# A decoder layer on one core: the sample rows' projection in four column groups, compression's first loads on two queues, and the state rows copied one stage later

## The chip, the core and the metric

The kernel runs on one core of a Trainium2 chip. Its five engines are TensorE (PE), VectorE (DVE), ScalarE (ACT), GpSimd (POOL) and SyncE (SP); SP, ACT and POOL also issue DMAs, each on a queue of its own. The metric is the device time of one execution in microseconds (us); the kernel before has a median of 2557.69 over three runs (2557.21 to 2561.19).

## The reference

One layer of a decoder takes 1024 rows of a prompt and 8 sample rows (one new token of each of 8 sequences with 4096 tokens in a paged cache). Eight heads do sparse attention over compressed, selected and windowed keys ("NSA"), eight do stick-breaking attention. Cut to what matters here:

```python
def project(xn, pos, w_in, g_q, g_k):            # for 1024 prompt rows and for 8 sample rows
    p = xn @ w_in                                 # 1024 x 2840
    q, kv, gates, sb = ...                        # slices of the columns of p
    q = rope(rms_norm(q, g_q), pos)               # 8 heads of 64
    k = rope(rms_norm(kv[:, :, :, 0], g_k[:, None, :]), pos)   # 3 branches x 2 heads
    ...
def compress(rows, w1, w2, pe):                   # blocks of 32 rows, stride 16
    return gelu((rows[idx] + pe) @ w1) @ w2
def sb_attend(q, q_pos, k, v, k_pos):             # stick breaking, q·k over all cached pages
    z = einsum('bthd,bshd->bhts', q, k) * HEAD_DIM ** -0.5
    suffix = cumsum(log_1m, reverse=True) - log_1m
    a = where(mask, exp(log_sigmoid(z) + suffix), 0)
    return a @ v
window_sample = concat([s_win, win_s], axis=1)[:, 1:]          # state rows moved by one
```

Behind these come the output projection and a SwiGLU block. All arrays are 32-bit floats.

## The kernel before, in words

The stages run one after another, each in a block of its own with one program per engine: `project` (0 to 446 us), `compress` (to 782.7), `attend_new` (to some 916: the sample rows' sparse attention), `attend_prompt` (to some 1700: the prompt's heads, and the sample rows' values of the stick-breaking heads), then `mix_out` and `swiglu`.

**Projection (`project`, line 105).** There are nine row tiles: tile 0 holds the 8 sample rows, tiles 1 to 8 hold 128 prompt rows each. The 2840 columns are cut into six pieces `COLS`, five of 512 and one of 280; a piece of a tile is 8 matmuls (one per 128 of the inner dimension, line 382), accumulated in one of four PSUM banks `pp`. All of `w_in` (11.6 MB) stays in SBUF, loaded piece by piece by SP. Tiles run one after another, pieces in order. Beside the products TensorE turns x of the next tile (`x_transposes`, before piece 4) and the heads of the tile before (`head_transposes`, four groups, before pieces 4 and 5) into two banks `pt`. ScalarE squares x for its norm (`square`), copies each finished piece out of PSUM with the norm's factor (line 303, `proj_saved`), squares and roots the heads' sums, rounds the turned heads to `turned_hi` (`round_turned`, behind its copies of pieces 3 and 4) and stores rows. VectorE saves the turned x (`save_xT`), norms and rotates the heads (`rotate`, which ends in `roped`), and saves what rounding left over (`save_turned`, `turned_lo`).

In the same time the stick-breaking scores of the 8 sample rows are taken over 256 pages of the cache. For each page SP loads 256 KB into one of `KR` = 6 buffers (`key_page`), GpSimd multiplies it by the sample's query (`multiply`, line 234) into one of `PR` = 4 buffers, and VectorE sums it by heads (`reduce`, line 391). So GpSimd is at most four pages ahead of VectorE and SP six ahead of GpSimd. Where VectorE sums pages is written out by hand: `PAGES[n]` gives for tile n how many pages stand in each gap between its other work, eight of them inside `rotate`. For tile 0 that is 8 pages, for each of the other tiles 31. SP's queue holds, in order: x and weights, the page table, 16 loads of head constants (`gqk`, `rot`), then the key pages, with the x of tile n+2 behind the first group of tile n's pages. The first key page waits until the sample's query has been stored (`sbq_stored`), which needs piece 0 of tile 0 alone.

**Compression (`compress`, line 482).** SP loads position rows, eight pieces of prompt rows, the page table, the weights and then a share of the cache pages; GpSimd and ScalarE load the other shares. ScalarE's program (`first`, line 825) begins with the wait for the page table. TensorE turns page rows and multiplies them by the weights.

**The sample rows' sparse attention (`attend_new`, line 1354).** SP and GpSimd load the forced blocks, GpSimd then issues the copy of the state rows (4 MB from DRAM to DRAM, and 8 KB behind it), and once the selected block numbers are known (`ids_set`) SP, GpSimd and ScalarE gather the selected blocks, each its share (`gather`, line 1433: 64 by SP, 80 by GpSimd). SP waits for the copy at the end of the stage (`outs_stored`).

**The prompt's attention (`attend_prompt`, line 843).** GpSimd first loads a head (`load_head(1, 1)`) and then takes part in every step of the loop over heads; SP loads value pages of the cache all through.

## Time and profile before

| | |
|---|---|
| median of three runs | 2557.69 us (2557.21 to 2561.19) |
| the profiled execution | 2565.99 us, of which the span is 2564.4 us |
| TensorE busy, matmuls | 2274.3 us (89% of the span) |
| TensorE busy, weight loads beside them | 1856.0 us (72%) |
| VectorE busy | 1213.3 us (47%) |
| ScalarE busy | 798.7 us (31%) |
| GpSimd busy | 712.9 us (28%) |
| TensorE's mean granted clock | 0.926 of full speed |

The profile is one execution of the program, taken by the hardware profiler; its times are microseconds, and durations of single instructions are read from it. "Busy" counts instructions that work, not those that wait or issue DMAs. A row's idle time is that of the engine just before the instruction, followed by what ended it. TensorE's matmuls are pipelined and their ends modelled, and weight loads overlap them. The granted clock is the share of full speed that the chip gave TensorE: 1.00 is 2.4 GHz, 0.50 is 1.2 GHz, and a value between them is a mix over the stretch.

### The profile page before, as it was taken

To read this page: it belongs to the slowest core of one execution; us is meant where nothing else is said; L and a number is where in the kernel's file an instruction comes from. 1 tells how busy PE (TensorE), PEld (TensorE's weight loads), DVE (VectorE), ACT (ScalarE), POOL (GpSimd) and SP (SyncE) were. 2 spreads that over 40 slices of the span, in tenths; PEclk is the share of its full clock that TensorE was granted. 3 is DMA by queue.
4 is the path that set the end of the run, shared out by engine and by line. 5 is a ranking of instruction groups with operands and counts; after the bars stand their busy time and mean duration, and the time that the engine had idled before them with its cause. 6 is when DMAs were issued, how large, how long until landed. Compare 5 with 4: busy or idle time off the path is not lost. (4 is left out here: it accounts for less than half of the span.)

```text
span 2564.4 us, 44988 instructions
## 1 busy us (share of the span) xinstructions
PE 2274.3 (89%) x13982; PEld 1856.0 (72%) x13982; DVE 1213.3 (47%) x1851; ACT 798.7 (31%) x1362; POOL 712.9 (28%) x780
## 2 busy tenths in 40 slices
PE   8999994798886768899899889697999999999998
PEld 2444442698883457677766677486999999999998
DVE  1778775233333246566566666663111111145554
ACT  2122221233330035545455555322111111133332
POOL 1998985565523512122122211000000000000000
PEclk9999997599998879878789999898999999999999
DMA  7688886644448463555265523322111111122200
GB/s 261 204 263 266 253 260 207 148 123 115 113 99 245 89 168 105 145 139 138 80 165 145 136 92 99 110 81 91 46 49 45 45 49 45 46 74 75 73 32 26
DMA packets 322185, 317.03 MB, mean 124 GB/s; under 512 B 132354, under 2 KB 230060, under 8 KB 321668
## 3 DMA queue, kind: packets, MB, share of 16 engines
q1 hardware_dynamic: 255124, 240.17, 31.6%
q0 software_dynamic: 18448, 46.72, 7.5%
q10 hardware_dynamic: 48432, 27.93, 3.9%
q8 instruction: 88, 1.44, 0.2%
q14 instruction: 93, 0.76, 0.1%
HBM read 283.00 MB, written 36.44 MB: 125 GB/s over the span
## 5 line engine op out<-in xcount | busy, mean ns | idle before, releaser
L234 POOL TENSOR_TENSOR key_products<-key_pages,sb_q_rows 128x512 f32<-128x512 f32 x256 | 341.0, 1373 | 83.4 <-DMA key_pages<-in_cache_sb_kv 54.9
L382 PE MATMUL pp<-w_in_sb,xT_sb 128*128 128x512 f32 (+3 forms) x864 | 357.8, 575 | 6.3 <-DMA w_in_sb<-in_w_in 6.3
L2084 PE MATMUL pg<-h_turned_hi,w_gu_hi 128*128 128x344 f32 x1056 | 338.2, 320 | 9.9 <-DVE h_turned_lo L2132 9.9
L2086 PE MATMUL pg<-h_turned_hi,w_gu_lo 128*128 128x344 f32 x1056 | 338.1, 320 | 0.0
L2085 PE MATMUL pg<-h_turned_lo,w_gu_hi 128*128 128x344 f32 x1056 | 337.9, 320 | 0.0
L382 PEld LDWEIGHTS pp<-w_in_sb,xT_sb 128*128 128x128 f32 (+1 forms) x864 | 157.5, 184 | 197.4 <-issue 190.2
L2195 POOL DMA_DIRECT2D out_y_prompt<-y_rows x32 | 17.5, 546 | 905.3 <-DVE y_rows L2253 905.3
L1012 POOL TENSOR_SCALAR late<-late 128x128 f32<-128x128 f32 (+3 forms) x64 | 105.3, 1645 | 525.5 <-DVE late L1259 525.4
L2127 DVE TENSOR_TENSOR w_gu_lo<-late,w_gu_hi 128x512 fp32r<-128x512 f32 x88 | 60.9, 692 | 401.9 <-ACT w_gu_hi L2097 401.9
L2213 PE MATMUL py<-w_down_hi,act_hi 128*128 128x256 f32 x704 | 202.6, 288 | 16.6 <-DVE w_down_lo L2270 16.6
L2084 PEld LDWEIGHTS pg<-h_turned_hi,w_gu_hi 128*128 128x128 f32 x1056 | 199.4, 189 | 10.3 <-issue 9.7
L2215 PE MATMUL py<-w_down_hi,act_lo 128*128 128x256 f32 x704 | 202.0, 287 | 0.0
L2214 PE MATMUL py<-w_down_lo,act_hi 128*128 128x256 f32 x704 | 202.0, 287 | 0.0
L2086 PEld LDWEIGHTS pg<-h_turned_hi,w_gu_lo 128*128 128x128 f32 x1056 | 199.4, 189 | 0.0
L543 POOL DMA_DIRECT2D late<-in_cache_nsa_kv x256 | 156.8, 617 | 152.3 <-issue 152.0
L2085 PEld LDWEIGHTS pg<-h_turned_lo,w_gu_hi 128*128 128x128 f32 x1056 | 199.1, 189 | 0.0
L391 DVE TENSOR_REDUCE z_all<-key_products 128x8 f32<-128x512 f32 x256 | 168.5, 681 | 63.5 <-POOL key_products L234 63.4
L2097 ACT ACTIVATE w_gu_hi<-late 128x512 fp32r<-128x512 f32 x88 | 55.7, 633 | 416.1 <-PE pg L2086 410.0
L1255 DVE TENSOR_REDUCE minus_max<-scores 128x1 f32<-128x63 f32 (+4 forms) x192 | 104.1, 542 | 169.8 <-PE scores L1052 150.0
L686 PE MATMUL ph_c<-rows_turned_hi,w_cmp_hi 128*128 128x256 f32 (+1 forms) x544 | 171.0, 314 | 6.2 <-DVE rows_turned_lo L740 6.2
L740 DVE TENSOR_TENSOR rows_turned_lo<-px_c,rows_turned_hi 128x512 fp32r<-128x512 f32 x132 | 90.9, 691 | 173.0 <-ACT rows_turned_hi L800 173.0
L2265 DVE TENSOR_TENSOR act_lo<-swiglu_act,act_hi 128x1408 fp32r<-128x1408 f32 (+1 forms) x72 | 105.9, 1471 | 139.1 <-ACT act_hi L2237 139.1
(297 smaller groups left out, 4757.2 us busy)
## 6 DMA issues: line engine op xcount, KB each, us to landing
key_pages<-in_cache_sb_kv SPq DMA_DIRECT2D x256, 256.0 KB, 3.1
late<-in_cache_sb_kv SPq DMA_DIRECT2D x256, 256.0 KB, 3.0
late<-in_w_gate_up SPq DMA_DIRECT2D x88, 256.0 KB, 2.9
late<-in_cache_nsa_kv POOLq DMA_DIRECT2D x256, 64.0 KB, 2.6
late<-in_cache_nsa_kv SPq DMA_DIRECT2D x256, 64.0 KB, 2.5
late<-in_w_down SPq DMA_DIRECT2D x4, 2816.0 KB, 11.1
w_in_sb<-in_w_in SPq DMA_DIRECT2D x5, 2048.0 KB, 17.3
scratch_T_hi<-turned_hi ACTq DMA_DIRECT2D x8, 896.0 KB
```

Of the source, the lines that this page charges most:

```text
L234: eng.tensor_tensor(prod[:, m % PR], kr[:, m % KR], qb[:, b % 2], ALU.mult).then_inc(multiplied, 1)
L382: mm = eng.matmul(pp[0:R, m % 4, 0:b - a], xT[:, u, k, 0:R], w[:, k, a:b], start=(k == 0), stop=(k == KT - 1))
L391: eng.tensor_reduce(zd[:, b, :, NPAGE - 1 - p], prod[:, m % PR].rearrange("p (h d) -> p h d", h=NH), AX.X, ALU.add).then_inc(reduced, 1)
L543: eng.dma_start(pg[half:half + 64, h, i // 2, :, r, :], rows).then_inc(rows_loaded[who][h], 16)
L686: eng.matmul(out, w1_hi[:, kk, half, j, :], hi, start=(m == 0), stop=False)
L2084: eng.matmul(pg[:, e, c, 0:CW], w_hi[:, h, j, :], hT_hi[:, k, cols], start=k == 0, stop=False)
L2085: eng.matmul(pg[:, e, c, 0:CW], w_hi[:, h, j, :], hT_lo[:, k, cols], start=False, stop=False)
L2086: mm = eng.matmul(pg[:, e, c, 0:CW], w_lo[:, h, j, :], hT_hi[:, k, cols], start=False, stop=k == KT - 1)
L2213: eng.matmul(out, a_hi[:, h, j, :], wd_hi[:, f, :], start=f == 0, stop=False)
L2214: eng.matmul(out, a_hi[:, h, j, :], wd_lo[:, f, :], start=False, stop=False)
L2215: mm = eng.matmul(out, a_lo[:, h, j, :], wd_hi[:, f, :], start=False, stop=f == NF - 1)
L2265: eng.tensor_tensor(lo, src, hi.bitcast(F32), ALU.subtract).then_inc(a_lo_done, 1)
```

## The change

**In `project`:** the sample's eight matmuls of a piece go to four groups of PE columns: matmul k writes PSUM rows 32·(k mod 4) and up, so each group sums two of the eight, and VectorE adds the four groups (`sum_sample`: a copy and three additions of 8x512 with a drain before each addition) into `proj_sb`, from where ScalarE scales it. Pieces of tiles 0 and 1 alternate (`at` gives the new order of products). Weight pieces 0, 1, 2 are loaded first, with x of tile 1 behind piece 0; pieces 3, 4, 5 are issued behind key pages 2, 5 and 8. The 16 loads of constants go to GpSimd's queue. x of tile 2 is issued behind key page 10, x of tile n from 3 on behind the first page of group 1 of tile n-1. `PAGES` has a fifth entry (pages behind `rotate`) and new numbers; the head's squares stand behind piece 3, not behind piece 5; heads of the tile before are turned before pieces 1 and 2 (tile 2: 2 and 3), and ScalarE rounds them behind its copies of the same pieces. The orders of ScalarE and VectorE are written out anew.

**In `compress`:** position rows and prompt rows go from SP's queue to ScalarE's, ahead of its wait for the table.

**In `attend_new` and `attend_prompt`:** the copy of the state rows goes to GpSimd's queue in `attend_prompt`, behind `load_head(1, 1)`; SP waits for it at the end of that stage.

```diff
-        PAGES = [(0, 0, 0, 8)] + [(8, 7, 8, 8)] * TILES
+        PAGES = [(4, 6, 6, 8, 2), (0, 0, 0, 8, 4), (4, 0, 0, 8, 6)] + [(6, 6, 6, 8, 6)] * (TILES - 3)
+        PAGES.append((8, 7, 8, 8, NPG - sum(map(sum, PAGES)) - 31))
+        at = lambda n, c: 2 * c + n if n < 2 else 6 * n + c
 @block.sync
-                for c, (a, b) in enumerate(COLS):
-                    eng.dma_start(w[:, :, a:b], wv[:, :, a:b]).then_inc(w_loaded[c], 16)
-                    if c == 2:
-                        load(1)
+                load_w(0)
+                load(1)
                 eng.dma_start(table[:, :], ...)
-                ...                                    # 16 loads of gqk and rot
+                load_w(1)
+                load_w(2)
                 eng.wait_ge(table_loaded, 16)
                 eng.wait_ge(sbq_stored, 16)
-                ...                                    # pages by tile, load(n + 2) behind pages(n, 0)
+                for m in range(NPG):
+                    key_page(m)
+                    if m in (2, 5, 8):
+                        load_w(m // 3 + 3)
+                    for n in range(2, NTILE):
+                        if m == (10 if n == 2 else FIRST[n - 1][1]):
+                            load(n)
 @block.gpsimd
+                ...                                    # the 16 loads of gqk and rot
                 for m in range(NPG):
                     multiply(m)
 @block.scalar
+                square(0)
+                save(0, 0)
+                square(1)
+                save(1, 0)
+                for c in range(1, 6):
+                    save(0, c)                         # of tile 0: waits for summed, reads proj_sb
+                    save(1, c)
+                    if c == 3:
+                        square_heads(0)
+                        root_heads(0)
+                square(2)
+                square_heads(1)
+                store_rows(0)
+                root_heads(1)
+                for n in range(2, NTILE):
+                    if n + 1 < NTILE:
+                        square(n + 1)
+                    for c in range(6):
+                        save(n, c)
+                        if n == 2:
+                            ...                        # rounds heads of tile 1 at c = 2, 3; stores
+                        else:
+                            if c in (1, 2):
+                                round_turned(n - 1, (0, 1) if c == 1 else (2, 3))
+                            if c == 4:
+                                store_rows(n - 1)
+                        if c == 3:
+                            square_heads(n)
+                            root_heads(n)
+                        if c == 5:
+                            store_turned(n - 1)
 @block.tensor
                 def head_transposes(n, groups):
                     eng.wait_ge(roped, n + 1)
+                    eng.wait_ge(proj_saved, at(n, 4) + 1)
+                def product(n, c):
+                    ...
+                        if n == 0:
+                            r0 = 32 * (k % 4)
+                            mm = eng.matmul(pp[r0:r0 + NB, m % 4, 0:b - a], xTs[:, k, :], w[:, k, a:b], start=k < 4, stop=k >= 4)
+                x_transposes(0)
+                for c in range(6):
+                    product(0, c)
+                    if c == 0:
+                        x_transposes(1)
+                    if c == 5:
+                        x_transposes(2)
+                    product(1, c)
+                for n in range(2, NTILE):
+                    for c in range(6):
+                        if n == 2:
+                            if c == 0:
+                                head_transposes(0, range(4))
+                            if c in (2, 3):
+                                head_transposes(1, (0, 1) if c == 2 else (2, 3))
+                        elif c in (1, 2):
+                            head_transposes(n - 1, (0, 1) if c == 1 else (2, 3))
                         if c == 4 and n + 1 < NTILE:
                             x_transposes(n + 1)
+                        product(n, c)
 @block.vector
+                def sum_sample(c):
+                    (a, b), bank = COLS[c], at(0, c) % 4
+                    out = pj[0:NB, 0, a:b]
+                    eng.wait_ge(proj_done, at(0, c) + 1)
+                    eng.tensor_copy(out, pp[0:NB, bank, 0:b - a])
+                    for r in range(1, 4):
+                        eng.drain()
+                        ins = eng.tensor_tensor(out, pp[32 * r:32 * r + NB, bank, 0:b - a], out, ALU.add)
+                    ins.then_inc(summed, 1)
+                save_xT(0); row_rstd(0); sum_sample(0); save_xT(1); row_rstd(1); sum_sample(1)
+                reduce_all(0, 0); sum_sample(2); reduce_all(0, 1); sum_sample(3)
+                reduce_all(0, 2); sum_sample(4); rotate(0); sum_sample(5); save_xT(2)
+                reduce_all(0, 4); save_turned(0, range(4)); rotate(1); save_turned(1, (0, 1))
+                reduce_all(1, 4); save_turned(1, (2, 3)); reduce_all(2, 0); save_xT(3)
+                rotate(2); reduce_all(2, 4)
+                for n in range(3, NTILE):
+                    reduce_all(n, 0); save_turned(n - 1, (0, 1))
+                    reduce_all(n, 1); save_turned(n - 1, (2, 3)); reduce_all(n, 2)
+                    if n + 1 < NTILE:
+                        save_xT(n + 1)
+                    rotate(n)
+                    reduce_all(n, 4)
 compress, @block.sync to first() on ScalarE
-                for kk, s in enumerate("kv"):
-                    eng.dma_start(pe[:, kk, :], ...).then_inc(pe_loaded, 16)
-                for k in range(4):
-                    for r in range(2):
-                        eng.dma_start(pg[:, 3, k, :, r, :], rows).then_inc(prompt_loaded, 16)
                 def first():
+                    ...                                # the same ten loads
                     eng.wait_ge(table_ready, 16)
 attend_new, @block.gpsimd, to attend_prompt, @block.gpsimd
-                eng.dma_start(io["win_s_out"][:, 0:WINDOW - 1, :], io["state"][:, 1:WINDOW, :]).then_inc(outs_stored, 16)
-                eng.dma_start(io["win_s_out"][:, WINDOW - 1, :], io["win_new"]).then_inc(outs_stored, 16)
                 load_head(1, 1)
+                eng.dma_start(io["win_s_out"][:, 0:WINDOW - 1, :], io["state"][:, 1:WINDOW, :]).then_inc(state_stored, 16)
+                eng.dma_start(io["win_s_out"][:, WINDOW - 1, :], io["win_new"]).then_inc(state_stored, 16)
```

## Rows read from the trace of the kernel before

**Rows 1.** Windows by stage: us, busy PE PEld DVE ACT POOL, PEclk, DMA, GB/s

```profile
0.00:446.00 446.00, 383.34 (x1062) 181.77 (x1062) 294.08 (x410) 89.97 (x189) 341.22 (x261) 0.94 0.77 246
446.00:782.70 336.70, 289.89 (x2264) 280.25 (x2264) 105.57 (x182) 101.43 (x181) 158.15 (x259) 0.91 0.51 125
782.70:916.00 133.30, 88.56 (x432) 52.12 (x432) 43.86 (x95) 4.91 (x9) 52.45 (x90) 0.81 0.56 135
```

**Rows 2.** Groups by line, 0 to 440 us

```profile
L382 PE MATMUL pp<-w_in_sb,xT_sb 128*128 128x512 f32 (+3 forms) x864 | 357.8, 575 | 6.3 <-DMA w_in_sb<-in_w_in 6.3
```

**Rows 3.** Timeline of GpSimd, 50 to 440 us; start, duration, instruction, count, idle before

```profile
55.50 47.12 POOL L234 TENSOR_TENSOR key_products<-key_pages,sb_q_rows 128x512 f32<-128x512 f32 x35 [54.90 <-DMA key_pages<-in_cache_sb_kv]
...
115.48 31.57 POOL L234 TENSOR_TENSOR key_products<-key_pages,sb_q_rows 128x512 f32<-128x512 f32 x25 [1.69 <-DVE z_all L391]
...
160.55 31.63 POOL L234 TENSOR_TENSOR key_products<-key_pages,sb_q_rows 128x512 f32<-128x512 f32 x25 [1.69 <-DVE z_all L391]
...
421.63 3.34 POOL L234 TENSOR_TENSOR key_products<-key_pages,sb_q_rows 128x512 f32<-128x512 f32 x2 [1.16 <-DVE z_all L391]
```

**Rows 4.** Timeline of ScalarE, one tile and the end of the projection

```profile
99.37 0.69 ACT L303 ACTIVATE proj_sb<-pp,ss_sb 128x512 f32<-128x512 f32 x1 [12.19 <-PE pp L382]
...
113.11 0.69 ACT L303 ACTIVATE proj_sb<-pp,ss_sb 128x512 f32<-128x512 f32 x1 [5.78 <-PE pp L382]
...
119.97 0.69 ACT L303 ACTIVATE proj_sb<-pp,ss_sb 128x512 f32<-128x512 f32 x1 [6.18 <-PE pp L382]
...
438.18 0.20 ACT L329 ACTIVATE gates<-gates_raw 8x24 f32<-8x24 f32 x1
```

**Rows 5.** Timeline of TensorE, the same tile

```profile
135.00 1.44 PE L361 MATMUL pt<-ident,proj_sb 128*128 128x128 f32 x6 [2.67 <-DVE turned_lo L459]
```

**Rows 6.** Windows, behind that wait (columns as rows 1; PEclk is the granted clock)

```profile
135.00:140.00 5.00, 5.00 (x13) 2.87 (x14) 3.93 (x8) 0.94 (x3) 5.00 (x5) 0.66 0.72 229
```

**Rows 7.** Timeline of TensorE, the sample's first pieces

```profile
12.36 26.15 PE L382 MATMUL pp<-w_in_sb,xT_sb 128*8 128x512 f32 x64 [6.31 <-DMA w_in_sb<-in_w_in]
```

**Rows 8.** Timeline of TensorE, a decode product in four column groups

```profile
964.76 1.13 PE L1120 MATMUL decode_ps<-late,weights_dec 128*32 128x512 f32 x8
```

**Rows 9.** Timeline of VectorE, a rotation's ends and a sum from PSUM

```profile
101.22 1.09 DVE L411 TENSOR_REDUCE head_ss<-qk_squares 128x14 f32<-128x896 f32 x1 [2.55 <-ACT qk_squares L319]
...
116.02 1.67 DVE L442 TENSOR_TENSOR roped<-rot_a,qk_squares 128x896 f32<-128x896 f32 x1
...
802.64 0.69 DVE L1654 TENSOR_TENSOR late<-dec_ps,sel_consts 128x512 f32<-128x512 f32 x1 [5.54 <-PE dec_ps L1489]
```

**Rows 10.** DMA issues: KB each, median us from issue to landing

```profile
x_sb<-in_x_prompt SPq DMA_DIRECT2D x8, 512.0 KB, 4.5
...
late<-scratch_h_s SPq DMA_DIRECT2D x1, 1024.0 KB, 29.8
```

**Rows 11.** Timeline of GpSimd, the issue of the state rows' copy

```profile
792.61 0.63 POOL L1465 DMA_DIRECT2D out_win_s_out<-in_state_nsa_window  x1
```

**Rows 12.** Timeline of SP and TensorE, compression's start

```profile
451.25 0.40 SPq L599 DMA_DIRECT2D page_table_sb<-in_page_table  x1
...
460.21 19.03 SPq L543 DMA_DIRECT2D late<-in_cache_nsa_kv  x18
...
472.06 0.72 PEld L640 LDWEIGHTS px_c<-ident,late 128*128 128x128 f32 x4 [7.67 <-DMA late<-in_cache_nsa_kv]
```

**Rows 13.** Timeline of SP, GpSimd and TensorE, gathering the selected blocks

```profile
811.15 79.35 SPq L1435 DMA_DIRECT2D kv_sel<-in_cache_nsa_kv  x64
...
884.29 0.59 POOL L1435 DMA_DIRECT2D kv_sel<-in_cache_nsa_kv  x1 [0.29 <-issue]
...
892.57 1.57 PE L1534 MATMUL dec_ps<-ident,kv_sel 128*128 128x128 f32 x8 [2.27 <-DMA kv_sel<-in_cache_nsa_kv]
```

**Rows 14.** Timeline of GpSimd and VectorE, start of the prompt's attention

```profile
932.11 0.66 POOL L1012 TENSOR_SCALAR late<-late 128x128 f32<-128x128 f32 x1
...
932.88 0.42 DVE L1269 TENSOR_TENSOR_SCAN late<-late 128x128 f32<-128x128 f32 x1 [6.95 <-POOL late L1012]
```

More of the change, by code:

```diff
@@ L288, in round_turned, with save @@
                         ins.then_inc(rounded, 1)
-                square(0)
-                for n in range(NTILE):
-                    R, u = rows(n), n % 2
-                    if n + 1 < NTILE:
-                        square(n + 1)
-                    for c, (a, b) in enumerate(COLS):
-                        if n >= 2 and c == 0:
+                def save(n, c):
+                    R, u, (a, b) = rows(n), n % 2, COLS[c]
+                    if c == 0:
+                        if n >= 2:
                             eng.wait_ge(sb_stored, 16 * (n - 1))
@@ L381, in _ @@
-                        for k in range(KT):
-                            mm = eng.matmul(pp[0:R, m % 4, 0:b - a], xT[:, u, k, 0:R], w[:, k, a:b], start=(k == 0), stop=(k == KT - 1))
-                        mm.then_inc(proj_done, 1)
+                        product(n, c)
                 head_transposes(TILES, range(4))
@@ L398, in save_xT @@
                         eng.wait_ge(x_turned, 2 * n + b + 1)
[L399 removed]
+                        out = xT[:, u, 4 * b:4 * b + 4, :] if n else xTs[:, 4 * b:4 * b + 4, :]
+                        eng.tensor_tensor(out, px[:, b, :].rearrange("p (k r) -> p k r", k=4)[:, :, 0:R],
                                           gat[:, 4 * b:4 * b + 4].to_broadcast([P, 4, R]), ALU.mult).then_inc(x_ready, 1)
```

159 lines of the change are left out of this document (92 added, 67 removed).

## The prediction

> **What bounds the kernel now.** I read the busy time by stage first. Of the 446 us before compression begins, TensorE is busy 383 and GpSimd 341 [rows 1]: the reader is to see two engines that are both nearly full, and neither full alone. The groups by line say what fills TensorE: 864 matmuls of the projection [rows 2]. GpSimd's timeline then shows which engine sets the pace. Its page products start at 55.50 and end at 424.97; 25 of them run back to back in 31.57 us (1.26 each), and one prompt tile, from 115.48 to 160.55, is 45.07 us for 31 pages [rows 3], so 13.5 us are left for the six that run while VectorE rotates the heads. ScalarE copies one 512-column piece every 6.86 us (113.11 to 119.97) [rows 4]. TensorE's own need per tile is so 5 x 6.86 + 3.75 (280 columns, in proportion) = 38.1 us of products and some 4 of transposes. That is 42 us, and the tile takes 45. TensorE's timeline shows where the rest goes: it idles 2.67 us for VectorE's copy of turned heads [rows 5] and then has a granted clock of 0.66 in five microseconds [rows 6], so 3.4 of them at 1.2 GHz and 1.7 lost. Today GpSimd's pages pace VectorE, whose order is fixed, and VectorE paces TensorE.
>
> All sums are made against the profiled execution: 2565.99 us, span 2564.4. The median of the runs is 2557.69, so I subtract 8.3 at the end.
>
> **1. The sample's products** are six pieces, some 38 us today; the first 64 of the 96 matmuls take 26.15 [rows 7]. After the change four column groups run at once. The nearest row is the decode product in four groups, 8 matmuls of 512 columns in 1.13 us [rows 8], where one alone would be 0.43. So 2.2 us a piece, 1.2 for the short one, 12.2 in all: 26 us of TensorE's work go. Bounds: 10 us (no fill) to 38 (no overlap). Added are 24 sums of 8x512 on VectorE. A sum of 512 columns out of PSUM is 0.69 us [rows 9]; four with their drains I put at 3.0 a piece, bounds 2.8 and 4.
>
> **2. From the start to tile 2.** The first product begins at 12.36, slow at first as now, and is done at 15.4; its sum at 18.4; x of tile 1 is turned and saved at 19.7. TensorE then runs five 6.86 + 3.75 + 4 x 2.2 + 1.2 + one turn of x, 1.1, = 49 us, to 69, where tile 1 ends now just before 99.37 [rows 4]. But VectorE's order puts the sum of piece 5 and the save of tile 2's x behind the sample's rotation, and that behind the sum of piece 4 (product done at 52, sum at 55). Between the sums stand 16 pages. GpSimd's first page can come at about 30: the sample's query is stored at 23, and two loads follow, at the 3 to 4.5 us that a load takes to land [rows 10]. Weight pieces 4 and 5, 2 MB each, now stand between pages in one queue, which can hold those 16 pages up by 0 to 6 us; I take 3. So the rotation starts at 58. From its first to its last instruction's end it takes 16.5 us (101.22 to 117.69 [rows 9]); sum 3.0, save of x 1.3, two pages and copies 2.5 follow: TensorE starts tile 2 at about 82 instead of 99. Lead: 17 us.
>
> The 16 loads of head constants move ahead of GpSimd's products and beside the first weights. One issue on that queue is 0.63 us [rows 11], so 10 us in all and over before the first page. What they take from the first weights I bound by 0 and 4 us and put at 1, inside the 17. The Trainium skill, page "DMA: Bandwidth & Descriptors", section "Queues, rings and completion order", says that each DMA engine takes turns between the queues that have work. By that rule the loads would slow the weights rather than wait for them, nearer 4 us, and the sum would be 3 us later; no row of before has such a pair at the start.
>
> **3. Tile 2.** It starts with a slow clock, +2. The heads of tile 1 are turned before piece 2, and ScalarE rounds them only after its copy of that piece. VectorE stands at this wait for some 10 us, GpSimd can only be four pages ahead of it, and TensorE waits between pieces 2 and 3 for copy, rounding, VectorE's part and transposes: 0.9 + 0.6 + 0.7 + 1.1, passes of 512 columns at the 0.69 of rows 4 and 9, and 1.7 of clock. Tile 2 ends at 132 instead of 144: the lead is down to 12. Only 56 pages are scheduled by then, and I get the 57th product done at about 144. Today 66 are done at 147.05 (35 by 102.62, six in the rotation, 25 more [rows 3]). GpSimd's earlier start is used up.
>
> **4. Tiles 3 to 7.** One round, from the tile's first page product (0): the load of the next x is issued behind the seventh page, which waits for that product. Issues 1.2 and landing 4.5 [rows 10] make 5.7. ScalarE squares this x before anything else of the tile, some 1.7, copies pieces 0 and 1, 1.5, and rounds, 0.6: 9.5. VectorE's part and the transposes follow: piece 2 starts at 11 and ends at 20, with 2 us of slow clock after 6 of idling. The heads are free at 22.5. GpSimd stood at its four pages from 18.5 to 23. With six pages and the save of x the rotation starts at 28, ends 16.5 later, and page products up to the next first page take 4.5 more: 49. If x came in time it would be TensorE's chain: 42 + 1.7 of waiting beyond the transposes + 1.7 of clock = 45.4. I take 48, nearer the first, whose load has a row, against 45.07 now.
>
> **5. Last tile and tail.** 144 + 5 x 48 = 384. Forty pages follow, the rotation among them: the last is reduced 53 later, at 437. Today 13.2 us lie between the last page product and ScalarE's last instruction [rows 3, 4], some 4 of them the rest of a rotation; 9 remain: 446 against 438.18. Projection: **+8 us**. The work removed did not set the pace after tile 2.
>
> **6. Compression's first loads.** SP issues position and prompt rows before the page table (451.25) and its first cache page at 460.21; TensorE waits for that page until 472.06 [rows 12]. On two queues SP can start the table 5.1 us earlier (446.1), but the bytes are the same, so 3 to 5: **-4**, bounds 0 and -6. ScalarE's ten issues lie where it waits for the table today. After that TensorE bounds the stage (290 busy of 337 [rows 1]), so the gain lasts.
>
> **7. The state rows.** SP's 64 gathers take 79.35 us, 1.24 each [rows 13], and the 1 MB load before them 29.8 us to land [rows 10], while the copy's 4 MB share the engines. GpSimd's last gather is issued at 884.29, TensorE gets the last pages at 892.57 [rows 13]. Without the copy I expect SP near 1.04 each, done at 878, and GpSimd's own 80 gathers become the end: 884.9 + 2.7 to land = 887.6. **-5**. Bounds 0 (the copy was not what held SP) and -12 (GpSimd sooner as well).
>
> **8. The price in the prompt's attention.** Two issues, 1.2 us, stand before GpSimd's first maximum at 932.11, for which VectorE had waited 6.95 us [rows 14]; and 4 MB share the engines with value pages. **+2**, bounds +1 and +14 (all 4 MB in the way, at some 300 GB/s).
>
> Sum: +8 - 4 - 5 + 2 = +1: 2567, less 8.3, is 2559.
>
> **Rivals.** *A, slower.* One mechanism: loads in SP's one queue come late. ScalarE waits for x in each tile to the full (49 a round, +5), weights between pages hold GpSimd at the start (first page of tile 3 at 148, +4): with the rest +10, 2568. It decides from 48.5 a round on. For: each wait is in the order as written. Against: pages never waited for a load after the first.
>
> *B, faster.* The lead of 17 us survives: x comes in time, a round is 45.4, tile 3 begins at 141. Then 141 + 227 + 53 + 9 = 430, -8; in all -15, 2543. For: TensorE needs only 42 a tile. Against: points 3 and 4.
>
> *C, the copy only moves.* The state rows cost in attention what they gave, point 8 at +7: +6, 2564.
>
> **How the numbers follow.** About 0.2%, 5 us, is what a measurement of this kernel can tell from no change. The forecast (2551 to 2565 by itself) gets 0.36, A 0.26, B 0.33, C 0.05. Faster: B and 0.04 of the forecast, 0.37. Slower: A, C and 0.03, 0.34. Same: the rest, 0.29. The range goes from B less half of what points 1, 6 and 7 leave open (6) to A plus half of points 2 and 8 (9): 2537 to 2577.
>
> **What would show it.** Right: first page product near 30; a hole in TensorE of some 10 us before tile 2, near 70 to 82; rounds of 47 to 49 us in GpSimd's timeline; ScalarE's square waiting for x in each tile; last ScalarE instruction of the projection near 446; TensorE's first wait in compression over 4 us sooner after the stage's start; the last gathered pages 5 us sooner within theirs. Wrong: rounds of 45, a projection that ends before 430 or after 456, or SP's gathers still at 79 us.

## The result: 45 us slower, and where the time went

The changed kernel takes 2604.49 us (median of four, 2597.24 to 2620.47) against 2559.44 before: 1.0179 times as long, 95% interval 1.0149 to 1.0208. Its profiled execution took 2620.47 us, span 2618.9, which is 54.5 more than the span before. The windows below are cut where a stage's first instruction stands (columns as in [rows 1]); the last three are the first round of heads in the prompt's attention (to SP's first stored row), its other rounds, and all that follows. First the kernel after, then the three windows of before that no row above shows.

```profile
0.00:486.78 486.78, 362.58 (x1062) 178.66 (x1062) 309.46 (x434) 87.46 (x189) 354.53 (x277) 0.90 0.74 225
486.78:822.50 335.72, 290.77 (x2264) 282.64 (x2264) 105.87 (x182) 101.65 (x181) 158.45 (x259) 0.90 0.53 125
822.50:951.01 128.51, 90.65 (x432) 52.86 (x433) 43.73 (x95) 4.91 (x9) 52.31 (x88) 0.82 0.48 108
951.01:1067.75 116.74, 81.68 (x538) 64.72 (x538) 57.17 (x104) 48.91 (x92) 20.17 (x21) 0.78 0.60 168
1067.75:1668.60 600.85, 541.43 (x3654) 421.56 (x3654) 381.73 (x656) 314.25 (x573) 122.86 (x115) 0.88 0.47 125
1668.60:2618.90 950.30, 894.75 (x6032) 858.94 (x6032) 331.78 (x406) 239.66 (x318) 19.58 (x36) 0.97 0.19 60
```

```profile
916.24:1012.69 96.45, 80.38 (x538) 63.60 (x538) 56.97 (x104) 48.81 (x92) 18.97 (x19) 0.84 0.61 160
1012.69:1613.70 601.01, 537.58 (x3654) 419.41 (x3654) 381.23 (x656) 313.95 (x573) 122.50 (x115) 0.89 0.46 125
1613.70:2564.40 950.70, 894.52 (x6032) 858.80 (x6032) 331.58 (x406) 239.62 (x318) 19.58 (x36) 0.97 0.19 60
```

The reader is to compare the lengths: projection 486.78 against 446.09 (+40.7), compression 335.7 against 336.6 (-0.9), the sample rows' attention 128.5 against 133.5 (-5.0), the first round of heads 116.7 against 96.5 (+20.3), the rest within 0.4 each. The sample's six pieces took 40.0 us of TensorE before (start of the first to start of the next tile's first product, without the transposes between) and take 12.0 now, 28 less. TensorE's busy time in the projection fell by only 20.8 us (362.58 against 383.34 [rows 1]; the granted clock of the stage is 0.90 instead of 0.94), and the stage grew by 40.7: the removed work did not shorten it.

Two stretches of the projection show where the time went. TensorE's timeline has the sample's first product 21.4 us later than before (12.36 [rows 7]); a later piece of it takes 1.90 us:

```profile
33.74 3.22 PE L419 MATMUL pp<-w_in_sb,x_sample_turned 128*8 128x512 f32 x16 [27.61 <-DMA w_in_sb<-in_w_in]
...
41.38 9.76 PE L421 MATMUL pp<-w_in_sb,xT_sb 128*128 128x512 f32 x16 [3.39 <-DVE xT_sb L460]
51.07 1.90 PE L419 MATMUL pp<-w_in_sb,x_sample_turned 128*8 128x512 f32 x16
```

GpSimd's timeline has its first page at 48.42 (the forecast said 30), and from tile 3 on one round after the other, 49.2 and 50.6 us long here, 50.0 on average from 161.88 to 412.08. Before, a tile took 45.07 [rows 3].

```profile
48.42 3.86 POOL L234 TENSOR_TENSOR key_products<-key_pages,sb_q_rows 128x512 f32<-128x512 f32 x3 [35.73 <-DMA key_pages<-in_cache_sb_kv]
...
56.82 3.73 POOL L234 TENSOR_TENSOR key_products<-key_pages,sb_q_rows 128x512 f32<-128x512 f32 x3 [4.54 <-DMA key_pages<-in_cache_sb_kv]
...
161.88 18.05 POOL L234 TENSOR_TENSOR key_products<-key_pages,sb_q_rows 128x512 f32<-128x512 f32 x14 [1.69 <-DVE z_all L451]
...
211.10 14.37 POOL L234 TENSOR_TENSOR key_products<-key_pages,sb_q_rows 128x512 f32<-128x512 f32 x11 [1.69 <-DVE z_all L451]
...
261.69 14.37 POOL L234 TENSOR_TENSOR key_products<-key_pages,sb_q_rows 128x512 f32<-128x512 f32 x11 [1.69 <-DVE z_all L451]
```

In such a round (these three fences: SP, ScalarE, TensorE) SP issues the next x behind seven pages, ScalarE waits for it before everything else, and TensorE waits 7.12 us for the heads that stand behind ScalarE:

```profile
270.17 0.37 SPq L182 DMA_DIRECT2D x_sb<-in_x_prompt  x1
```

```profile
275.59 1.06 ACT L252 ACTIVATE squares_sb<-x_sb 128x1024 f32<-128x1024 f32 x1 [16.91 <-DMA x_sb<-in_x_prompt]
```

```profile
279.68 1.51 PE L405 MATMUL pt<-ident,proj_sb 128*128 128x128 f32 x6 [7.12 <-DVE turned_lo L520]
```

And in the first round of heads TensorE, VectorE, ScalarE and GpSimd all stand still for some 15 us (the third fence is a window of it): TensorE waits 17.64 us for value pages, which took 16.7 us to land (median of 16 issued between 952 and 1004; the second fence is a DMA issue row).

```profile
1003.04 1.97 PE L1218 MATMUL decode_ps<-late,weights_dec 128*32 128x512 f32 x8 [17.64 <-DMA late<-in_cache_sb_kv]
```

```profile
late<-in_cache_sb_kv SPq DMA_DIRECT2D x16, 256.0 KB, 16.7
```

```profile
990.00:1000.00 10.00, 0.00 (x0) 0.00 (x0) 0.00 (x0) 0.00 (x0) 0.00 (x0) 0.50 0.45 192
```

### The profile page after: what moved, and what is told of

Its sections match the earlier page's. It is cut to its first block and busy times, and to the rows that moved or that the text cites. A ratio compares the mean times of both kernels' runs of the same rounds, so it can differ in the third digit from the quotient of the medians.

```text
span 2618.9 us, 45031 instructions
## 1 busy us (share of the span) xinstructions
PE 2261.9 (86%) x13982; PEld 1859.4 (71%) x13982; DVE 1229.7 (47%) x1875; ACT 796.8 (30%) x1362; POOL 727.9 (28%) x796
## 5 line engine op out<-in xcount | busy, mean ns | idle before, releaser
L421 PE MATMUL pp<-w_in_sb,xT_sb 128*128 128x512 f32 (+1 forms) x768 | 324.4, 581 | 3.4 <-DVE xT_sb L460 3.4
L421 PEld LDWEIGHTS pp<-w_in_sb,xT_sb 128*128 128x128 f32 x768 | 150.2, 199 | 164.2 <-issue 154.4
L1272 ACT ACTIVATE probs<-scores,minus_max 128x63 f32<-128x63 f32 (+4 forms) x192 | 109.2, 569 | 213.8 <-DVE minus_max L1353 210.0
```

The lines of the kernel that those rows point to most:

```text
L421: mm = eng.matmul(pp[0:R, m % 4, 0:b - a], xT[:, u, k, 0:R], w[:, k, a:b], start=(k == 0), stop=(k == KT - 1))
L1272: eng.activation(pr[:, s % 2, 0:w], S[:, s % 2, 0:w], ACT.Exp, bias=nm[:, s:s + 1]).then_inc(exp_done, 1)
```

## The experiments

Single executions scatter by 15 us and more to either side (the last section shows a large part of it), so each experiment is read by the lengths of its stages in its one profiled execution; the table has them, in us, beside the timed result (each ratio is against runs of the kernel before on the same chip, so it is not the quotient of two medians of the table). "Gathers" is the sample rows' attention, "1st round" the first round of heads. Rows with the same code in a stage show how far a length can be trusted: the projection of before, b1 and b3 takes 446.1 to 449.9 us, the first round 90.2 to 96.5 in the ten kernels without the copy in it.

| kernel | projection | compression | gathers | 1st round | median, and ratio to before with its interval |
|---|---|---|---|---|---|
| before | 446.1 | 336.6 | 133.5 | 96.5 | 2559.4 |
| after | 486.8 | 335.7 | 128.5 | 116.7 | 2604.5, 1.0179 (1.0149 to 1.0208) |
| a1_const_act | 480.0 | 335.1 | 130.1 | 117.0 | 2615.5, 1.0202 (1.0131 to 1.0272) |
| a2_const_late | 483.3 | 334.9 | 130.3 | 112.8 | 2606.2, 1.0172 (1.0118 to 1.0225) |
| a3_copy_back | 485.4 | 334.2 | 130.9 | 95.7 | 2591.3, 1.0105 (1.0056 to 1.0155) |
| a4_x_early | 464.4 | 333.6 | 127.6 | 113.9 | 2596.5, 1.0125 (1.0068 to 1.0183) |
| a5_const_few | 468.5 | 334.3 | 126.8 | 116.8 | 2595.6, 1.0165 (1.0113 to 1.0217) |
| b1_copy_alone | 447.6 | 335.9 | 127.6 | 116.7 | 2578.1, 1.0081 (1.0046 to 1.0116) |
| b2_const_alone | 461.8 | 337.2 | 130.5 | 95.9 | 2577.6, 1.0071 (1.0045 to 1.0097) |
| b3_compress_alone | 449.9 | 334.1 | 133.8 | 95.7 | 2559.6, 0.9997 (0.9972 to 1.0021) |
| c2_all | 446.7 | 334.7 | 129.6 | 93.2 | 2565.7, 1.0038 (1.0009 to 1.0067) |
| c3_more_pages | 447.7 | 334.2 | 130.6 | 95.8 | 2557.0, 0.9979 (0.9959 to 0.9999) |
| c4_round_first | 440.1 | 335.4 | 133.8 | 92.2 | 2548.2, 0.9973 (0.9954 to 0.9993) |
| e1_before_half | 405.5 | 336.2 | 133.3 | 96.2 | one run |
| e2_fixed_half | 422.6 | 333.7 | 131.4 | 95.8 | one run |
| e3_half_round_first | 405.1 | 334.8 | 133.8 | 90.2 | one run |

**The constants.** The loads go to ScalarE's queue (a1), behind weight piece 2 (a2), or are cut to five, with copies on the core making the rest (a5).

```diff
a1, @block.scalar
+                ...                                    # the 16 loads, ahead of square(0)
a2, @block.gpsimd
+                eng.wait_ge(w_loaded[2], 16)
                 ...                                    # the 16 loads
a5, @block.gpsimd
+                eng.dma_start(gqk[:, 0, :], io["g_q"][0].partition_broadcast(P)).then_inc(c_loaded, 16)
+                for r in range(3):
+                    eng.dma_start(gqk[:, 8 + 2 * r, :], io["g_k"][0, r].partition_broadcast(P)).then_inc(c_loaded, 16)
+                eng.dma_start(rot[:, 0], ...).then_inc(c_loaded, 16)
+                eng.wait_ge(c_loaded, 16 * 5)
+                ...                                    # ten copies of 128x64; rot[:, 1:] on ScalarE's queue later
```

> The changed kernel, but its 16 loads of head constants are issued on ScalarE's queue, as early as on GpSimd's. Theory Q (GpSimd's queue itself slows the weights while its small rows are under way): the first product of the sample starts at 12 to 17 us instead of 33.74, the first page product at 28 to 34 instead of 48.42, and as rounds of 50 us keep what was gained at the start, the projection and the whole get 15 to 20 us shorter: 2584 to 2590 against 2604. Rival P (the place: any load beside the first weights costs this): the first product stays near 33, the time at 2600 to 2608. Rival N (TensorE and the pages don't hand the start on): first product early, time unchanged.

> The changed kernel, but GpSimd issues the 16 loads of head constants only when weight piece 2 has landed, on the same queue. Theory Q (the queue slows whatever runs beside it): the first product starts at 12 to 17 us, but the first key pages and weight pieces 3 to 5 now run beside the constants: first page product near 40 to 48, gaps of 10 us or more in the first dozen pages, and the whole 0 to 12 us shorter: 2592 to 2604. Rival P (it is the place beside the first weights): first product at 12 to 17, first page product near 30, whole 15 to 20 shorter, 2584 to 2590.

> The changed kernel, but only five of the 16 loads of head constants stand before GpSimd's products: each row of the norm's factors once, the copies for the other heads made by GpSimd in SBUF, and the rotation table of the prompt tiles on ScalarE's queue behind piece 3 of tile 1. Theory R (the many small rows take the engines' time, on either queue: first product at 12.05 without them, 22.54 with them on ScalarE's queue, 33.74 on GpSimd's): first product at 15 to 19, the first page product at 26 to 32, tile 3's first page at 148 to 155 instead of 161.88, the whole 7 to 14 us shorter than the changed kernel's 2604: 2590 to 2597. Rival D (weight pieces between pages and VectorE's order set the start in any case): tile 3's first page over 158, the whole within 5 us of 2604.

The sample's first product in TensorE's timelines of a1, a2 (with the product of piece 3) and a5:

```profile
22.54 3.60 PE L419 MATMUL pp<-w_in_sb,x_sample_turned 128*8 128x512 f32 x16 [16.50 <-DMA w_in_sb<-in_w_in]
```

```profile
12.05 3.60 PE L420 MATMUL pp<-w_in_sb,x_sample_turned 128*8 128x512 f32 x16 [5.97 <-DMA w_in_sb<-in_w_in]
...
55.32 2.06 PE L420 MATMUL pp<-w_in_sb,x_sample_turned 128*8 128x280 f32 x16 [8.64 <-DMA w_in_sb<-in_w_in]
```

```profile
16.89 3.60 PE L424 MATMUL pp<-w_in_sb,x_sample_turned 128*8 128x512 f32 x16 [10.83 <-DMA w_in_sb<-in_w_in]
```

With 16 loads on GpSimd's queue the first weights are there at 33.74, on ScalarE's at 22.54, with five loads on GpSimd's at 16.89, with none beside them at 12.05. So theories Q and P hold a part each: the loads hold the first weights from either queue, and from GpSimd's by twice as much (21.7 us against 10.5). In the kernel after, between 8 and 30 us, the DMA view by queues (packets, MB, share of the 16 engines' time) has GpSimd's queue (q0) hold 61.5% of the engines for 0.72 MB:

```profile
q0 software_dynamic: 500, 0.72, 61.5%
q1 hardware_dynamic: 1137, 2.45, 35.1%
```

The packets of the traces say what is dear. From GpSimd's queue the 14 loads of 256-byte rows go as 224 packets of 2,048 bytes (eight rows each) that take 1.04 us on average, where a packet of weights of the same size takes 0.10: 14.5 us of all 16 engines. The two tables of 512-byte rows (`rot`) go as 144 packets of 4,096 bytes at 0.19 us, 1.7 us in all, so they are not the price. From ScalarE's queue the same 14 loads go as 1,792 packets of 256 bytes at 17 ns, 1.9 us of 16 engines, and while the first weights wait the engines are not full (a1, first fence: a DMA share of 0.72). What holds the weights there by 10.5 us is therefore not the engines' time, and no run shows what it is. Nor do the runs tell the size of the rows from their being one row of DRAM read for all 128 partitions. The kernel before shows the same loads where nobody waits for them: with only these on their way SP's queue moves 20 GB/s at a DMA share of 0.08 (second fence), and a load takes 11.7 us to land (third).

```profile
10.00:15.00 5.00, 0.00 (x0) 0.00 (x0) 0.00 (x0) 0.00 (x0) 0.00 (x0) 1.00 0.72 180
```

```profile
40.00:45.00 5.00, 5.00 (x13) 0.99 (x11) 0.42 (x1) 0.00 (x0) 0.00 (x0) 1.00 0.08 20
```

```profile
g_qk_sb<-in_g_q SPq DMA_DIRECT2D x8, 32.0 KB, 11.7
```

Moving them is not enough. In a2 they run beside weight pieces 3 to 5, TensorE waits until 55.32 for piece 3, and the projection is 3.5 us shorter, which is no more than the scatter; in a1 it is 6.8 us shorter, of the 11 at the start. So a1 and a2 gained less than their theories said. Five loads give back 18.3 us of the projection, more than expected (tile 3's first page at 142.98, not 148 to 155). The timed results of the three (1.0202, 1.0172 and 1.0165 against 1.0179) can't confirm these gains: their intervals are 26 to 36 us wide. GpSimd's timeline of a5 has the first page at 31.44, and tile 3's first page at 142.98, where the forecast put 30 and 144 for a start that the constants don't hold:

```profile
31.44 1.26 POOL L235 TENSOR_TENSOR key_products<-key_pages,sb_q_rows 128x512 f32<-128x512 f32 x1 [14.90 <-DMA key_pages<-in_cache_sb_kv]
...
142.98 18.38 POOL L235 TENSOR_TENSOR key_products<-key_pages,sb_q_rows 128x512 f32<-128x512 f32 x14 [1.69 <-DVE z_all L456]
```

**x of the next tile.** In a4 it is loaded behind the rotation of tile n-2.

```diff
-                        if m == (10 if n == 2 else FIRST[n - 1][1]):
+                        if m == (10 if n == 2 else FIRST[n - 2][4]):
```

> The changed kernel, but x of tile n (n from 3 on) is loaded behind the rotation of tile n-2, some 20 us sooner. Theory X (ScalarE's square of the next x, which stands first in a tile and waits 16.91 us for its load, makes the rounds of 50 us): the wait is gone, GpSimd's rounds fall from 50 to 45 or 46, the whole 18 to 25 us shorter: 2580 to 2586. Rival H (heads turned before pieces 1 and 2, rounded behind the copies, are what stretches a round): rounds stay at 49 to 50, the time within 5 us of 2604.

The projection is 22.4 us shorter, the timed kernel some 14 (1.0125 against 1.0179). ScalarE's square starts after 1.38 us of issue, and GpSimd's rounds are 44.6 us here, 45.8 on average; theory X holds, its rival H does not. Rows of ScalarE and of GpSimd:

```profile
204.69 1.06 ACT L252 ACTIVATE squares_sb<-x_sb 128x1024 f32<-128x1024 f32 x1 [1.38 <-issue]
```

```profile
206.35 25.42 POOL L234 TENSOR_TENSOR key_products<-key_pages,sb_q_rows 128x512 f32<-128x512 f32 x20 [1.69 <-DVE z_all L451]
...
250.99 25.39 POOL L234 TENSOR_TENSOR key_products<-key_pages,sb_q_rows 128x512 f32<-128x512 f32 x20 [1.69 <-DVE z_all L451]
```

**The copy.** In a3 it is back in the sample rows' attention; b1 is the kernel before with this part of the change alone.

```diff
a3, from attend_prompt to attend_new (b1: the other way, on the kernel before)
+                eng.dma_start(io["win_s_out"][:, 0:WINDOW - 1, :], io["state"][:, 1:WINDOW, :]).then_inc(outs_stored, 16)
+                eng.dma_start(io["win_s_out"][:, WINDOW - 1, :], io["win_new"]).then_inc(outs_stored, 16)
```

> The changed kernel, but the copy of the state rows stands again in the sample rows' sparse attention. Theory C (in the prompt's attention the copy holds the first value pages, for which TensorE waits 17.64 us until 1003.04): that wait goes, the first round of heads is 20 us shorter, the gathers 5 longer, the whole 13 to 17 shorter: 2587 to 2592 against 2604. Rival (the hole there comes of the later start or of SP's own first loads, not of the copy): the wait stays over 10 us and the time rises by 5 to 2609.

> The kernel before with one part of the change: the state rows' copy issued in the prompt's attention. Theory C (the copy takes the engines from the first value pages, whatever the projection does): the first round of heads, from SP's first load of the stage to its first stored row, grows from 96 to 113 to 117 us, the gathers' stage shrinks by 2 to 5, the whole 11 to 16 us longer than before: 2571 to 2577 against some 2560. Rival (only together with the rest of the change): the first round stays at 96, the time within 5 us of before or shorter.

In both directions the first round of heads moves by 20 to 21 us, with the new projection and without it. Value pages issued in the first 52 us of b1's stage take 11.8 us to land (median, DMA issue row), and 3.5 in a3. Over all the runs above the gathers' stage is 132.4 us with the copy in it (nine runs) and 128.6 without (seven): 3.8 gained, 20 paid.

```profile
late<-in_cache_sb_kv SPq DMA_DIRECT2D x18, 256.0 KB, 11.8
```

The packets show why 4 MB cost 20 us. In the kernel after the copy goes as 64 packets of 65,408 bytes, 2.46 us each, against some 0.1 us for a value page's packets of 2,048 bytes. Their starts form eight chains of eight, one packet behind the other, from 978.3 to 1000.3, and the DMA share falls to 0.45 once the other loads are through (the window of 990 to 1000 us above). So the copy holds about half of the 16 engines for 8 x 2.46 = 19.7 us, and a value page, whose 128 packets use all of them, waits for the held ones. That they are eight is read from the starts and the share; no run spreads the copy over all 16.

**The other two parts alone.** b2 is the kernel before with its constants on GpSimd's queue, b3 with compression's position and prompt rows on ScalarE's.

```diff
b2, from @block.sync to @block.gpsimd, ahead of the products
+                ...                                    # the 16 loads
b3, from @block.sync to first() on ScalarE
+                    ...                                # the ten loads of position and prompt rows
```

> The kernel before with one part of the change: the 16 loads of head constants on GpSimd's queue ahead of its products. Theory R (their small rows hold the weights): the sample's first product starts at 30 to 34 us instead of 12.36. Theory G on top of it (the page products set the end of the projection, TensorE has slack): the projection ends within 8 us of before's 446, and the whole is 0 to 8 us longer. Rival T (TensorE's late start is handed on): projection at 462 to 468, whole 15 to 22 us longer.

> The kernel before with one part of the change: position and prompt rows loaded by ScalarE in compression. Theory S (the bytes decide, and the prompt's rows are now late instead of the cache pages): compression's stage 334 to 336 us against 336.6, the whole within 5 us of before. Rival F (the forecast's 4 us are there): stage at 332.6 or less. Rival L: ScalarE's issues, 11.64 us for eight loads, make it longer: over 338.

b2 goes rival T's way: the first product at 33.40, the first page 9.3 us later than before, then 9.08 us in which VectorE stands at the sample's rotation, and 15.7 us of the 21 reach the end of the projection; timed, the kernel is some 18 us longer (1.0071). So the start is handed on in either order. In b3 TensorE waits 20.79 us for the prompt's rows until 473.24, 23.4 after the stage's start; before it waited until 26.0 after, for a cache page [rows 12]. The stage is 2.6 us shorter (1.9 as the mean over 12 kernels with the edit against four without), not 4.

```profile
33.40 26.84 PE L382 MATMUL pp<-w_in_sb,xT_sb 128*8 128x512 f32 x64 [27.43 <-DMA w_in_sb<-in_w_in]
```

```profile
64.78 4.92 POOL L227 TENSOR_TENSOR key_products<-key_pages,sb_q_rows 128x512 f32<-128x512 f32 x4 [52.14 <-DMA key_pages<-in_cache_sb_kv]
...
78.78 2.95 POOL L227 TENSOR_TENSOR key_products<-key_pages,sb_q_rows 128x512 f32<-128x512 f32 x2 [9.08 <-DVE z_all L391]
```

```profile
473.24 3.67 PE L634 MATMUL px_c<-ident,late 128*128 128x128 f32 x16 [20.79 <-DMA late<-out_nsa_p]
```

**Everything mended, and no gain.** c2 has few constants, early x, eight pages between tile 1's rotation and the wait for its rounded heads, and the copy in SwiGLU.

```diff
c2, @block.vector (beside the edits of a4 and a5; the copy goes to a GpSimd block in swiglu)
                 rotate(1)
-                save_turned(1, (0, 1))
                 reduce_all(1, 4)
-                save_turned(1, (2, 3))
                 reduce_all(2, 0)
+                save_turned(1, (0, 1))
+                save_turned(1, (2, 3))
```

> The changed kernel with all that the theories ask for: few constants (as in the kernel beside it), x of tile n behind the rotation of tile n-2, VectorE sums eight pages before it waits for tile 1's rounded heads, and the state rows' copy issued in the SwiGLU's first block, where DMAs are at 16% of the engines' time. If they add: projection 487 - 22 - 10 - 8 = 447 us, first round of heads 96, gathers 129: 2604 - 22 - 10 - 8 - 20 = 2544, some 15 below before. Rival: the copy costs in SwiGLU what it cost in attention (its weights come over the same engines): 2560; or the pages bound the projection again, and the parts don't add: projection at 455 or more, 2553.

Its projection takes 446.7 us: as long as before (446.1), with 28 us of TensorE's products gone. That is the 447 of the expectation, but not by its parts: the constants gave back 18.3 us (a5) and x 22.4 (a4), which is all of it, and the eight pages, expected to give 8, show no gain. The whole missed: not 15 us below before but some 10 above (1.0038), since the copy is not free in SwiGLU either (from its first load on, 8.6 us longer than before). What holds the projection? e1 and e2 halve the page work of the kernel before and of c2 (copy back).

```diff
+                    half = lambda t: t.rearrange("p (h d) -> p h d", h=NH)[:, :, 0:HD // 2]
-                    eng.tensor_tensor(prod[:, m % PR], kr[:, m % KR], qb[:, b % 2], ALU.mult).then_inc(multiplied, 1)
+                    eng.tensor_tensor(half(prod[:, m % PR]), half(kr[:, m % KR]), half(qb[:, b % 2]), ALU.mult).then_inc(multiplied, 1)
 ...                                                    # VectorE's sum likewise: [:, :, 0:HD // 2]
```

> The kernel before, but products and sums over 32 of the 64 features of each head of a page (the other half is left out; loads are whole). Theory G: GpSimd's product falls from 1.23 to some 0.65 us and the pages no longer set the pace: the projection falls to TensorE's chain, 42 to 43 us a tile, and ends at 400 to 425 us instead of 446. Rival T (TensorE or ScalarE set the pace already): within 6 us of 446.

> The kernel with few constants, early x, eight pages ahead of the wait for tile 1's heads and the copy back, with the same half products and sums. Theory G: the 26 us of TensorE's work that the reordered projection saves come out once the pages don't set the pace: it ends 15 to 26 us sooner than the kernel before with half products. Rival: the reordered projection has waits of its own, and ends within 8 us of it.

e1 confirms the forecast's reading of the kernel before: with half the page work its projection ends 40.6 us sooner, and TensorE waits for nothing between 150 and 380 us. (It halves GpSimd's products and VectorE's sums together, so it does not tell which of the two engines paced.) e2 was a miss: the reordered projection then ends 17 us *later* than the old order, which neither its theory nor its rival had. Windows of 50 us in both (columns as in [rows 1]), and for e2 what TensorE waited for between 150 and 380 (us in total, times, longest):

```profile
200.00:250.00 50.00, 50.00 (x152) 25.49 (x150) 28.46 (x60) 13.09 (x30) 28.07 (x39) 1.00 0.89 288
```

```profile
200.00:250.00 50.00, 47.84 (x144) 25.19 (x143) 27.64 (x61) 12.14 (x29) 27.99 (x37) 0.97 0.79 251
```

```profile
PE pt L411 <- DVE turned_lo L528: 10.8, 5, 2.2
```

Each tile of e2 has 2.2 us of waiting for `turned_lo`, and the granted clock is 0.97 over these 50 us instead of e1's 1.00. In the new order the heads' second pair of transposes stands one piece behind the first, while ScalarE rounds the first pair only behind its copy of that piece. Two kernels try the other order: rounding ahead of the copy, with half the page work (e3) and with the whole (c4). Both also sum two pages of each tile later, so that VectorE saves the first pair sooner; the two edits were not tried apart. c3 stands between c2 and c4 and has only more pages early.

```diff
c3, @block.vector and PAGES (copy back): 8, 3 and 4 pages around tile 1's saves
-                                  (0, 0, 0, 8, 4), (4, 0, 0, 8, 6)]
+                                  (0, 0, 0, 8, 8), (3, 4, 0, 8, 6)]
c4 and e3, @block.scalar, from tile 3 on; PAGES (4, 6, 8, 8, 6) for these tiles
+                        if n > 2 and c in (1, 2):
+                            round_turned(n - 1, (0, 1) if c == 1 else (2, 3))
                         save(n, c)
```

> The kernel with few constants and early x, the state rows' copy back in the sample rows' attention, and 15 pages instead of eight between the rotation of tile 1 and that of tile 2, some of them in VectorE's waits of 2.50 and 5.38 us for the rounded heads. Theory G (each page done before tile 3 takes 1.45 us from the end): projection 447 - 7 x 1.45 = 437, against 446 before; gathers as before, attention as before, SwiGLU without the copy's 8 us: 2 to 12 us below before. Rival: the seven pages hold up VectorE's part for TensorE, tile 3 starts 7 x 1.26 = 9 us later, and the projection stays at 446: within 5 us of before.

> The reordered projection with half products and sums (32 of 64 features; the rest is left out), few constants, early x and the copy back, with the same earlier rounding. Theory W: without the wait of 2.2 us a tile for turned_lo TensorE's clock stays up, a tile takes 41 to 42 us instead of 44.7, and the projection ends at 400 to 406 instead of 422.6, no later than the kernel before with half products (405.5). Rival (the order of transposes costs TensorE by itself): 44 us a tile, over 418.

> The kernel with more pages early, and from tile 3 on ScalarE rounds two groups of turned heads ahead of its copy of the piece instead of behind it; VectorE saves the first two groups behind four pages instead of six. Theory W (rounding behind the copy makes TensorE wait for turned_lo, 3.9 us a tile with early x, and the slow clock after it takes more): this wait falls below 1 us a tile, rounds from 47.2 to 45 or less, the projection from 447 to 436 to 440, the whole 8 to 14 us below before. Rival G (32 pages a tile at 1.45 us are 46.4 us whatever TensorE does): the wait goes, the rounds stay at 46 to 47, the whole 2 to 5 us below before.

c3 missed: seven more pages were done before tile 3, but the rounds grew to 47.2 us, and the projection stayed at 447.7, so pages alone do not pace the new order. TensorE waited 4.3 us a tile for `turned_lo` (first fence). e3 hits: tiles of 40.5 to 42.6 us, TensorE without a gap between 150 and 200 (second fence) and waiting 5.2 us in all until 380, end at 405.1. In c4 the wait falls to 0.9 us a tile, GpSimd works off 28 pages in one piece (1.26 us each), the rounds are 45.3 us, and the projection is 440.1, 6 us below before: just short of theory W's figures, and better than rival G's. Timed, c4 takes 2548.21 us, 0.9973 of before (0.9954 to 0.9993), some 7 us less where theory W had 8 to 14. It and c3 (0.9979, 0.9959 to 0.9999) are the only ones whose interval lies below 1, both by less than 0.3%, and the two can't be told apart. Now TensorE waits 2.3 us a tile for `roped`, that is, for VectorE and the pages.

```profile
PE pt L410 <- DVE turned_lo L527: 21.7, 5, 4.5
```

```profile
150.00:200.00 50.00, 50.00 (x154) 26.38 (x153) 30.37 (x63) 11.92 (x27) 30.07 (x40) 1.00 0.87 279
```

```profile
PE pt L410 <- DVE roped L510: 11.6, 5, 2.3
PE pt L410 <- DVE turned_lo L527: 4.7, 5, 1.9
```

```profile
143.75 35.26 POOL L235 TENSOR_TENSOR key_products<-key_pages,sb_q_rows 128x512 f32<-128x512 f32 x28 [1.69 <-DVE z_all L456]
...
189.10 35.25 POOL L235 TENSOR_TENSOR key_products<-key_pages,sb_q_rows 128x512 f32<-128x512 f32 x28 [1.69 <-DVE z_all L456]
```

## Why the prediction was wrong

The forecast was 2559, with a range of 2537 to 2577, and 2604.49 was measured. The sum was +1; three of its eight steps put a cost far too low.

**Step 2, the constants: priced 1, bounds 0 and 4, measured 18.** The step gives no row for its bound; 4 us is about what 1 MB takes at the 300 GB/s of step 8. Bytes were not the price: these loads held the first weights by 21.4 us (14 of them took 1.04 us a packet on GpSimd's queue), of which 18 reach tile 3's first page (161.88 against a forecast of 144) and 18.3 the end (a5). A row of before with such loads, though with nobody waiting for them, was at hand (11.7 us to land). With few constants steps 2 and 3 come out by number (a5's 31.44 and 142.98), in part by luck: GpSimd's pages stood 12.4 us behind the weight pieces there, where I took 3, TensorE began tile 2's products at 90.6 and not 82, and tile 3's first page still came 1 us sooner than forecast. Which term made up for it was not looked for. Step 1 was right: 1.90 us a piece against 2.2, 28 us of work gone against 26. The sentence on the Trainium skill's page "DMA: Bandwidth & Descriptors" pointed the right way (its 4 us is my upper bound, I took 1), and was still short. The page's section "Issuing engines are not separate DMA queues" says that DMAs of all issuing engines run on the same 16 DMA engines and interleave. The runs agree (weights held from either queue) and add that the same loads cost twice as much from GpSimd's queue as from ScalarE's (21.7 us against 10.5).

**Step 4, the rounds: 48 forecast, 50.0 measured.** The mechanism was the one written down (x behind the seventh page, the square first, then rounding, turning and a slow clock), and a4 shows it. My own chain gave 49, and I took 48, between it and the 45.4 of a round whose x comes in time; 2 us a round were missing, 10 in five, and 5 more in the last tile (66.8 from its first page to ScalarE's end, 62 forecast). Rival A had 49, and in this half it was right. With 18 + 10 + 5 on top of the forecast's +8 the projection's +40.7 is accounted for.

**Step 8, the copy: +2 forecast, bounds 1 and 14, measured +20.3.** The two issues cost the 1 us of the lower bound (VectorE's wait for GpSimd's maximum is 7.95 us instead of 6.95). The upper bound was worked out from bytes at some 300 GB/s on all engines, and the copy held about half of them for 20 us. Value pages land 16.7 us after issue instead of 3, and the whole first round waits for them. Step 7 was right (-5 forecast, -5.0 here, -3.8 over all runs, and GpSimd's gathers end the stage as it said), so rival C had the right sign and a third of the price.

**Step 6** was half right: -4 forecast, -0.9 here, -1.9 over all runs. The wait for a cache page went and one for the prompt's rows came (22.82 us here, 20.79 in b3). The eight loads take ScalarE 11.64 us to issue; whether this or the bytes beside them makes them late was not separated.

**The first section** was right on the kernel before: the page work paces the projection (e1), and TensorE's removed work shows in no stage (c2). It missed that the new order has a wait of its own (e2, e3). With that mended the two orders end level when the page work is halved (405.1 and 405.5); what else eats the new order's 28 us there, in its start and in its last tile, where TensorE waits 12 us for `turned_lo`, was not taken apart.

## What to carry to other kernels

Price a load by its packets (their number, the time of one, and how many engines they use) and by what else is on the engines at that moment, not by its bytes, and bound it by the nearest row with the same load in it, even if that row shows it where nobody waited for it. A transfer that moves out of one crowded stretch lands in another: look at the DMA share of the place it goes to, and at who waits there in order. When work is taken from an engine that does not set the pace, halve, in an experiment, the work of the one that you believe does: here it told what bounded the old order (40.6 us) and which wait the new order brought (2.2 us a tile).

## What the runs showed of the hardware

The other rounds of heads in the prompt's attention, the same instructions in all kernels, took 583.4 us in one execution (b2) and 612.3 in another (c3): VectorE's, ScalarE's and GpSimd's busy times agree within 1 us, TensorE's differ by 31, at a mean granted clock of 0.93 and 0.87. What lowers the clock in one execution and not in another, no run shows. This scatter is as large as most of the effects studied here. Columns as in [rows 1], b2 first:

```profile
1025.32:1608.67 583.35, 518.33 (x3654) 404.66 (x3654) 380.76 (x655) 314.31 (x573) 122.64 (x115) 0.93 0.48 129
```

```profile
1008.26:1620.58 612.32, 549.62 (x3654) 427.86 (x3654) 381.53 (x655) 314.18 (x573) 122.47 (x115) 0.87 0.46 123
```
